# Thirty low parts of split weights: an adding DMA in place of a GpSimd subtraction

## The chip, the cores and the metric

The kernel runs on one core of one Trainium2 chip, in one launch. The metric is the device time of one execution in microseconds (us). The engines are named as the profile names them: PE is the matrix engine (PEld its weight loads), DVE the vector engine, ACT the scalar engine, POOL the GpSimd engine, SP the queue engine that issues most transfers.

## The reference

Two layers of an encoder trunk over 256 tokens of width 2048, all in float32. Each layer is, cut to its core:

```
h = rms_norm(x, norm_mix);  z = h @ w_in          # u, v, q, k, v, mem-q, three branch gates
y_sgu, y_attn, y_mem = spatial gating(z), GQA(z), cross-attention(z, mem)
y = sum_i sigmoid(gate_i) * (branch_i @ w_br_i);  x = x + y @ w_out
a, b = split(rms_norm(x, norm_ffn) @ w_gate_up);  x = x + (silu(a) * b) @ w_down
```

Nearly all of the arithmetic is in matmuls of 256 tokens against float32 weights, 488 units of 1024 KB in the two layers, and each weight is used once.

## The kernel before, in words

**Split matmuls.** PE multiplies in the type float32r, which keeps fewer bits. To come near float32, each weight `w` is split into `w_hi` (w rounded to float32r) and `w_lo = w - w_hi`, and the activations likewise into `a_hi`/`a_lo` or `b_hi`/`b_lo`. A product is three matmuls: hi by `w_hi` (L353), hi by `w_lo` (L354), lo by `w_hi` (L355).

**Halves.** The host lays all weights out as one stream of 1 MB units (128 x 2048 float32), in the order in which PE uses them, and works on *half units* h (128 x 1024, 512 KB), numbered from 0 to 975, 488 a layer. One half is 12 matmuls of 512 columns on PE (two k blocks, two token blocks, three products).

**The pipeline of a half.** SP loads a unit into one of four `raw` slots (`load_unit`), when the unit that was there has been split. ACT writes `w_hi` of the half (L581) into one of four split slots, and waits for that until PE has used half h-4 (`half_used`). Then `w_lo` is made by a subtraction of two SBUF operands: by DVE (L862), or for some halves by POOL (L304). PE waits ahead of the first of its 12 matmuls for the low part of that half: `lo_ready` where DVE makes it, `pool_lo` where POOL does.

**Which halves are POOL's.** `on_pool(h)` is true for every fourth half of a stretch of 60 in each layer: 176, 180, ..., 232 in the first layer and the same plus 488 in the second, 15 a layer and 30 in all. The stretch holds the last column chunk of the gated branches, `w_out`, and the first FFN chunks. In it DVE also turns (transposes) y and x and writes the low parts of activations.

**Order.** Each engine's program is written out by hand; POOL does nothing else in the stretch, and its queue goes through the 15 halves in order. Half 184 is the first of a `chunk(0, *B, halves=2)`, so PE changes there from `a_hi` to `b_hi`, which makes it easy to find in the trace.

Of the kernel before, what the change touches and what calls it, by code (L numbers as in the profile page):

```python
# [4 lines left out]
F32 = mybir.dt.float32  # L5
F32R = mybir.dt.float32r
I32 = mybir.dt.int32
ALU = mybir.AluOpType
# [115 lines left out]
def trunk(nc, weights, x_in, xT_in, mem_in, memT_in, vecs_in, gains_in, sguT_in, rope_in, bias_in, out):  # L124
    with ExitStack() as ctx:
# [4 lines left out]
        def sem(name):  # L130
            return ctx.enter_context(nc.semaphore(name))
# [49 lines left out]
        oT_ps = tr[:, 2:4, :]  # L181
        raw_loaded = [sem(f"raw_loaded{s}") for s in range(RAW_SLOTS)]
        hi_ready, lo_ready, half_used = sem("hi_ready"), sem("lo_ready"), sem("half_used")
        pool_lo = sem("pool_lo")
        taken = [sem(f"taken{i}") for i in range(3)]
        tr_done, tr_free = sem("tr_done"), sem("tr_free")
        op_hi = sem("op_hi")
# [41 lines left out]
        @block.sync  # L229
        def _(sp):  # L230
            stream = weights.rearrange("l u p n -> (l u) p n")

            def load_memory(s):
                kt = slice(s * HALF_KT, (s + 1) * HALF_KT)
                sp.dma_start(memT[:, kt, :], memT_in[:, kt, :]).then_inc(mem_loaded[s], 16)

            def load_unit(u):
                s = u % RAW_SLOTS
                freed = 2 * (u - RAW_SLOTS) + 2
                sp.wait_ge(lo_ready, freed - pool_before(freed))  # L240
                if on_pool(freed - 2):
                    sp.wait_ge(pool_lo, pool_before(freed))
                sp.dma_start(raw[:, s, :], stream[u]).then_inc(raw_loaded[s], 16)
            sp.dma_start(raw[:, 0, 0:COLS], stream[0, :, 0:COLS]).then_inc(raw_loaded[0], 16)
            sp.dma_start(raw[:, 0, COLS:HALF], stream[0, :, COLS:HALF]).then_inc(quarter_loaded, 16)
            for s in range(RAW_SLOTS):
                if s > 0:
                    sp.dma_start(raw[:, s, 0:HALF], stream[s, :, 0:HALF]).then_inc(raw_loaded[s], 16)
                    load_memory(2 * s)
                sp.dma_start(raw[:, s, HALF:], stream[s, :, HALF:]).then_inc(second_loaded[s], 16)  # L250
                if s > 0:
                    load_memory(2 * s + 1)
            for u in range(RAW_SLOTS, DEPTH * N_UNITS):
                if u == MEMROW_UNIT:
                    sp.dma_start(mem_rows, mem_in.rearrange("b (t p) d -> p (b t) d", p=P)).then_inc(memrow_loaded, 16)
                if u == XT_UNIT:
                    sp.dma_start(xT, xT_in).then_inc(xT_loaded, 16)
                if u == X_UNIT:
                    sp.wait_ge(h_ready, NC)
                    sp.dma_start(x[:, :, :], x_in.rearrange("b (t p) d -> p (b t) d", p=P)).then_inc(x_loaded, 16)  # L260
                if u == MEM_UNIT:
                    sp.wait_ge(tr_done, TR_Y0)
                    for s in range(FULL):
                        load_memory(s)
                load_unit(u)
            out_rows = out.rearrange("b (t p) d -> p (b t) d", p=P)
            for c in range(NC - 1):
                sp.wait_ge(x_final, c + 1)
                sp.dma_start(out_rows[:, :, columns(c)], x[:, :, columns(c)]).then_inc(stored, 16)
            sp.wait_ge(x_final, NC)  # L270
            sp.dma_start(out_rows[:, 0, columns(NC - 1)], x[:, 0, columns(NC - 1)]).then_inc(stored, 16)
            sp.wait_ge(x_final, NC + 1)
            sp.dma_start(out_rows[:, 1, D - COLS:D - COLS // 2], x[:, 1, D - COLS:D - COLS // 2]).then_inc(stored, 16)
            sp.wait_ge(stored, 16 * (NC - 1 + TB + 1))


        @block.gpsimd
        def _(pool):
            n = Counts()
            pool.memset(prob_b[:, :, :], 0.0).then_inc(ident_ready, 1)  # L280
            pool.memset(ident[:, :], 0.0).then_inc(ident_ready, 1)
            pool.wait_ge(ident_ready, 2)
            pool.affine_select(out=ident[:, :], in_=ident[:, :], compare_op=ALU.not_equal, fill=1.0,
                               base=0, pattern=[[-1, P]], channel_multiplier=1).then_inc(ident_ready, 1)

            def load_bias(k, layer):
                pool.wait_ge(bias_used, n.at("bias", 1))
                pool.sem_inc(load_step, 1)
                pool.dma_start(bias[:, k % 2, :], bias_in[layer, k:k + 1, :].to_broadcast([P, COLS])  # L289
                               ).then_inc(bias_loaded[k % 2], 16)  # L290
                n.add("bias")

            def scale_head(a):
                pool.wait_ge(inv_ready, n.at("head", 1))
                pool.tensor_tensor(prob(a), prob(a), inv[:, a % 2, :].unsqueeze(2).to_broadcast([P, TB, SEQ]),  # L295
                                   ALU.mult).then_inc(prob_ready, 1)
                n.add("head")

            def split_to(position):
                while n.n.get("half", 0) < position:  # L300
                    h = n.n.get("half", 0)
                    if on_pool(h):
                        pool.wait_ge(hi_ready, h + 1)
                        pool.tensor_tensor(w_lo[:, h % SPLIT_SLOTS, :],  # L304
                                           raw[:, h // 2 % RAW_SLOTS, h % 2 * HALF:(h % 2 + 1) * HALF],
                                           w_hi[:, h % SPLIT_SLOTS, :].bitcast(F32), ALU.subtract
                                           ).then_inc(pool_lo, 1)
                    n.add("half")
            pool.wait_ge(half_used, FULL)
            pool.sem_inc(load_step, 1)  # L310
            pool.dma_start(rope[:, :, :, :], rope_in).then_inc(rope_loaded, 16)
            for layer in range(DEPTH):
                pool.wait_ge(scored, n.at("head", 1))
                pool.sem_inc(load_step, 1)
                pool.dma_start(sguT, sguT_in[layer]).then_inc(layer_loaded, 16)
                pool.dma_start(gains, gains_in[layer].to_broadcast([P, 3 * HD])).then_inc(layer_loaded, 16)
                load_bias(0, layer)
                load_bias(1, layer)
                at = layer * 2 * N_UNITS
                for a in range(N_HEADS):  # L320
                    split_to(at + HEADS_AT + 2 * a + 10)
                    scale_head(a)
                    if a in (3, 7, 11):
                        load_bias(2 + a // 4, layer)
                for k in range(5, N_BRANCH * NC):
                    split_to(at + BIAS_FREE[k - 2] + 1)
                    load_bias(k, layer)
                split_to(at + 2 * N_UNITS)
# [3 lines left out]
        def _(pe):  # L332
            n = Counts()

            def half(acc_i, hi, lo, kt, first, last):
                at = n.at("half")
                slot = at % SPLIT_SLOTS
                for k in range(HALF_KT):
                    if at == 0 and k == 0:
                        pe.wait_ge(first_op, 1)  # L340
                        pe.wait_ge(first_ready, 1)
                    elif k == 0 and on_pool(at):
                        pe.wait_ge(pool_lo, pool_before(at + 1))
                    elif k == 0 or at == 0:
                        pe.wait_ge(lo_ready, at + 1 - pool_before(at + 1))
                    if at == 0 and k == 1:
                        pe.wait_ge(mem_ready, 1)
                    wh = w_hi[:, slot, k * COLS:(k + 1) * COLS]
                    wl = w_lo[:, slot, k * COLS:(k + 1) * COLS]
                    for t in range(TB):  # L350
                        o = acc[acc_i][:, t, :]
                        tok = slice(t * P, (t + 1) * P)
                        pe.matmul(o, hi[:, kt + k, tok], wh, start=first and k == 0, stop=False)  # L353
                        pe.matmul(o, hi[:, kt + k, tok], wl, start=False, stop=False)  # L354
                        mm = pe.matmul(o, lo[:, kt + k, tok], wh, start=False, stop=last and k == HALF_KT - 1)  # L355
                mm.then_inc(half_used, 1)
                n.add("half")
# [206 lines left out]
        def _(act):  # L564
# [6 lines left out]
            def split(halves):  # L571
                for _ in range(halves):
# [6 lines left out]
                    if h >= SPLIT_SLOTS:  # L579
                        act.wait_ge(half_used, h - SPLIT_SLOTS + 1)  # L580
                    act.activation(w_hi[:, h % SPLIT_SLOTS, :], raw[:, slot, part * HALF:(part + 1) * HALF],  # L581
                                   ACT.Copy).then_inc(hi_ready, 1)
                    n.add("half")

            def chunk_done(lead):
# [886 lines left out]
```

## Time and profile before

| what | value |
|---|---|
| time, median of two runs | 2724.76 us (2724.66 and 2724.87) |
| profiled execution: span from first to last instruction | 2722.7 us, 2.1 us under that median |
| PE busy | 2716.4 us of the span |
| DVE, ACT, POOL busy | 1903.3, 1261.4, 119.6 us |
| POOL's weight subtractions | 30, 74.3 us |
| granted TensorE clock | 1.00 throughout |
| moved by DMA | 533.76 MB |

The profiled execution's own time is its span with what lies around it; the 2.1 us between the span and the median of the runs stand for that. In the profile a line such as L354 is the line of the kernel's text. Busy time of matmuls is counted so that overlaps count once; a single matmul's shown duration (389 ns) is longer than the step from one to the next.

### The profile page before, as it was taken

To read this page: it belongs to the slowest core of one execution; us is meant where nothing else is said; L and a number is where in the kernel's file an instruction comes from. 1 tells how busy PE (TensorE), PEld (TensorE's weight loads), DVE (VectorE), ACT (ScalarE), POOL (GpSimd) and SP (SyncE) were. 2 spreads that over 40 slices of the span, in tenths; PEclk is the share of its full clock that TensorE was granted. 3 is DMA by queue.
4 is the path that set the end of the run, shared out by engine and by line. 5 is a ranking of instruction groups with operands and counts; after the bars stand their busy time and mean duration, and the time that the engine had idled before them with its cause. 6 is when DMAs were issued, how large, how long until landed. Compare 5 with 4: busy or idle time off the path is not lost.

```text
span 2722.7 us, 30019 instructions
## 1 busy us (share of the span) xinstructions
PE 2716.4 (100%) x12090; PEld 2251.5 (83%) x12090; DVE 1903.3 (70%) x2515; ACT 1261.4 (46%) x1511; POOL 119.6 (4%) x90
## 2 busy tenths in 40 slices
PE   9999999999999999999999999999999999999999
PEld 7888888888888888888888888888888888888887
DVE  7888566688766576556878885666887665775665
ACT  6555444444444344434454654444454443444443
POOL 0001000122000000000000010001210000000000
PEclk9999999999999999999999999999999999999999
DMA  9554555555555555555555545555555555555553
GB/s 367 193 194 154 188 202 197 201 186 215 185 201 196 191 196 221 197 190 198 189 185 186 195 152 186 203 205 194 185 201 190 197 195 191 196 190 197 184 204 141
DMA packets 77802, 533.76 MB, mean 196 GB/s; under 512 B 8896, under 2 KB 9152, under 8 KB 15072
## 3 DMA queue, kind: packets, MB, share of 16 engines
q1 hardware_dynamic: 74800, 523.67, 53.5%
q0 software_dynamic: 2288, 7.47, 1.0%
q8 instruction: 95, 1.56, 0.2%
q10 hardware_dynamic: 576, 0.71, 0.1%
q14 instruction: 43, 0.35, 0.0%
HBM read 529.72 MB, written 2.10 MB: 195 GB/s over the span
## 4 chain that ended last, share of the span: by engine, by line
PE 97%; DVE 1%; DVEq 0%; ACT 0%; DMA 0%; POOL 0%; issue 0%; ACTq 0%
PE acc L354 32%; PE acc L355 32%; PE acc L353 32%; PE acc L421 1%; DVE w_lo L862 0%; PE tr L433 0%; PE tr L450 0%; PE tr L449 0%; PE tr L451 0%; ACT rows L626 0%; DMA y<-memT_in 0%; ACT w_hi L581 0%; POOL prob_b L295 0%; DVEq L1031 0%; PE acc L483 0%
## 5 line engine op out<-in xcount | busy, mean ns | idle before, releaser
L862 DVE TENSOR_TENSOR w_lo<-raw,w_hi 128x1024 fp32r<-128x1024 f32 x945 | 1162.7, 1235 | 764.0 <-ACT w_hi L581 754.8
L581 ACT ACTIVATE w_hi<-raw 128x1024 fp32r<-128x1024 f32 x975 | 1030.5, 1061 | 1345.1 <-PE acc L355 1341.6
L353 PE MATMUL acc<-w_hi,b_hi 128*128 128x512 f32 x1952 | 761.1, 390 | 0.7 <-DVE b_lo L1081 0.7
L354 PE MATMUL acc<-w_lo,b_hi 128*128 128x512 f32 x1952 | 760.2, 389 | 0.0
L355 PE MATMUL acc<-w_hi,b_lo 128*128 128x512 f32 x1952 | 759.9, 389 | 0.0
L353 PE MATMUL acc<-w_hi,a_hi 128*128 128x512 f32 x1944 | 757.3, 390 | 0.0
L354 PE MATMUL acc<-w_lo,a_hi 128*128 128x512 f32 x1944 | 756.4, 389 | 0.0
L355 PE MATMUL acc<-w_hi,a_lo 128*128 128x512 f32 x1944 | 756.3, 389 | 0.0
L353 PEld LDWEIGHTS acc<-w_hi,b_hi 128*128 128x128 f32 x1952 | 366.9, 188 | 77.5 <-issue 1.4
L355 PEld LDWEIGHTS acc<-w_hi,b_lo 128*128 128x128 f32 x1952 | 366.8, 188 | 76.1
L354 PEld LDWEIGHTS acc<-w_lo,b_hi 128*128 128x128 f32 x1952 | 366.9, 188 | 75.9
L355 PEld LDWEIGHTS acc<-w_hi,a_lo 128*128 128x128 f32 x1944 | 364.9, 188 | 75.7
L353 PEld LDWEIGHTS acc<-w_hi,a_hi 128*128 128x128 f32 x1944 | 364.9, 188 | 75.7 <-DVE w_lo L862 0.2
L354 PEld LDWEIGHTS acc<-w_lo,a_hi 128*128 128x128 f32 x1944 | 364.9, 188 | 75.3
L920 DVE STREAM_TRANSPOSE tr<-rows 32x256 f32<-32x256 f32 x384 | 175.2, 456 | 8.4
L304 POOL TENSOR_TENSOR w_lo<-raw,w_hi 128x1024 fp32r<-128x1024 f32 x30 | 74.3, 2477 | 302.8 <-ACT w_hi L581 302.8
L920 DVE STREAM_TRANSPOSE tr<-x 32x256 f32<-32x256 f32 x160 | 73.0, 456 | 3.4
L295 POOL TENSOR_TENSOR rows<-rows,stats 128x512 f32<-128x512 f32 x12 | 14.4, 1196 | 1125.2 <-DVE stats L1051 1125.2
L1358 DVE SCALAR_TENSOR_TENSOR rows<-acc,stats,rows 128x512 f32<-128x512 f32 x88 | 61.7, 743 | 0.0
L909 DVE STREAM_TRANSPOSE rows<-y 32x256 f32<-32x256 f32 x128 | 55.8, 436 | 2.7 <-ACT w_hi L581 0.5
L1019 DVE TENSOR_TENSOR x<-acc,x 128x1024 f32<-128x1024 f32 x31 | 37.7, 1217 | 0.0
L289 POOL DMA_DIRECT2D bias<-bias_in x24 | 13.1, 547 | 364.8 <-DVEq L1013 364.8
(148 smaller groups left out, 834.5 us busy)
## 6 DMA issues: line engine op xcount, KB each, us to landing
raw<-weights SPq DMA_DIRECT2D x484, 1024.0 KB, 4.8
bias<-bias_in POOLq DMA_DIRECT2D x24, 256.0 KB, 4.5
raw<-weights SPq DMA_DIRECT2D x7, 512.0 KB, 9.1
y<-memT_in SPq DMA_DIRECT2D x14, 256.0 KB, 6.6
rows<-mem_in SPq DMA_DIRECT2D x1, 2048.0 KB, 16.3
x<-xT_in SPq DMA_DIRECT2D x1, 2048.0 KB, 20.7
x<-x_in SPq DMA_DIRECT2D x1, 2048.0 KB, 7.3
out<-x SPq DMA_DIRECT2D x3, 512.0 KB, 7.5
```

Source lines behind the costliest of these rows:

```text
L295: pool.tensor_tensor(prob(a), prob(a), inv[:, a % 2, :].unsqueeze(2).to_broadcast([P, TB, SEQ]), ALU.mult).then_inc(prob_ready, 1)
L304: pool.tensor_tensor(w_lo[:, h % SPLIT_SLOTS, :], raw[:, h // 2 % RAW_SLOTS, h % 2 * HALF:(h % 2 + 1) * HALF], w_hi[:, h % SPLIT_SLOTS, :] ...
L353: pe.matmul(o, hi[:, kt + k, tok], wh, start=first and k == 0, stop=False)
L354: pe.matmul(o, hi[:, kt + k, tok], wl, start=False, stop=False)
L355: mm = pe.matmul(o, lo[:, kt + k, tok], wh, start=False, stop=last and k == HALF_KT - 1)
L421: mm = pe.matmul(scores[:, a % 2, t * SEQ:(t + 1) * SEQ], q_, k_, start=True, stop=True)
L581: act.activation(w_hi[:, h % SPLIT_SLOTS, :], raw[:, slot, part * HALF:(part + 1) * HALF], ACT.Copy).then_inc(hi_ready, 1)
L862: dve.tensor_tensor(w_lo[:, h % SPLIT_SLOTS, :], raw[:, slot, part * HALF:(part + 1) * HALF], w_hi[:, h % SPLIT_SLOTS, :].bitcast(F32), AL ...
L909: last = dve.transpose(to[:, :, :, pq, :], src[:, :, :, part, :])
L920: last = dve.transpose(dst[:, :, :, pq, :], src[:, :, :, part, :])
L1019: last = dve.tensor_tensor(xc, acc[acc_i][:, :, :], xc, ALU.add)
L1358: last = dve.scalar_tensor_tensor(out=rows[:, r, t, :], in0=acc[acc_i][:, t, :], scalar=rs_ffn[:, t:t + 1], in1=rows[:, R_U, t, :], op0=AL ...
```

## The change

The 30 low parts are no longer made by POOL's subtraction. ACT, right behind the `w_hi` of such a half, writes the rounded half a second time, with the sign turned, into `w_lo` (`-w_hi`). POOL then issues a DMA that reads the raw half from HBM once more and adds it to what stands in `w_lo`, so that `w_lo` becomes `w - w_hi`. PE waits for that DMA's completion (it adds 16 to `pool_lo`). SP, which waited for `pool_lo` before it loaded over the raw slot, now waits for `neg_ready`, ACT's second write, since only ACT reads the slot. DVE's halves and PE's instructions stay as they are.

```diff
@@ load_unit, SP
                 if on_pool(freed - 2):
-                    sp.wait_ge(pool_lo, pool_before(freed))
+                    sp.wait_ge(neg_ready, pool_before(freed))
@@ split_to, POOL
                     if on_pool(h):
-                        pool.wait_ge(hi_ready, h + 1)
-                        pool.tensor_tensor(w_lo[:, h % SPLIT_SLOTS, :],
-                                           raw[:, h // 2 % RAW_SLOTS, h % 2 * HALF:(h % 2 + 1) * HALF],
-                                           w_hi[:, h % SPLIT_SLOTS, :].bitcast(F32), ALU.subtract
-                                           ).then_inc(pool_lo, 1)
+                        pool.wait_ge(neg_ready, pool_before(h + 1))
+                        pool.dma_start(w_lo[:, h % SPLIT_SLOTS, :],
+                                       weight_rows[h // 2, :, h % 2 * HALF:(h % 2 + 1) * HALF],
+                                       accum_op=ALU.add).then_inc(pool_lo, 16)
@@ half, PE
                     elif k == 0 and on_pool(at):
-                        pe.wait_ge(pool_lo, pool_before(at + 1))
+                        pe.wait_ge(pool_lo, 16 * pool_before(at + 1))
@@ split, ACT
                     act.activation(w_hi[:, h % SPLIT_SLOTS, :], raw[:, slot, part * HALF:(part + 1) * HALF],
                                    ACT.Copy).then_inc(hi_ready, 1)
+                    if on_pool(h):
+                        act.activation(w_lo[:, h % SPLIT_SLOTS, :], raw[:, slot, part * HALF:(part + 1) * HALF],
+                                       ACT.Copy, scale=-1.0).then_inc(neg_ready, 1)
                     n.add("half")
```

How the instructions stand, on the two engines that change. POOL at the end of the first layer (the 15 rows are the stretch, `bias` and `qT` rows its neighbours), before:

```order
L289 DMA bias<-bias_in 128x512 [waits bias_used] x8
L304 TENSOR_TENSOR w_lo<-raw,w_hi 128x1024 [waits hi_ready] x15
L315 DMA qT<-sguT_in 128x512 [waits scored]
```

and now:

```order
L290 DMA bias<-bias_in 128x512 [waits bias_used] x8
L305 DMA w_lo<-weights 128x1024 [waits neg_ready] x15
L315 DMA qT<-sguT_in 128x512 [waits scored]
```

The 15 computing instructions have become 15 DMA issues at the same place, behind a wait on ACT's second write. ACT around halves 176 and 180 of the first layer (L767 and L770, L762 and L765, L763 and L766 are the same sigmoids under the two files' line numbers), before:

```order
L581 ACTIVATE w_hi<-raw 128x1024 x7
L767 ACTIVATE rows<-rows 128x1024
L581 ACTIVATE w_hi<-raw 128x1024 x17
L762 ACTIVATE rows<-rows 128x1024
L763 ACTIVATE y<-y 128x2x512
```

and now:

```order
L581 ACTIVATE w_hi<-raw 128x1024 x7
L770 ACTIVATE rows<-rows 128x1024
L581 ACTIVATE w_hi<-raw 128x1024 x13
L584 ACTIVATE w_lo<-raw 128x1024
L581 ACTIVATE w_hi<-raw 128x1024 x4
L584 ACTIVATE w_lo<-raw 128x1024
L765 ACTIVATE rows<-rows 128x1024
L766 ACTIVATE y<-y 128x2x512
```

One negated copy stands behind every fourth `w_hi`, ahead of whatever ACT does next.

## Rows read from the trace of the kernel before

**Rows 1.** Page, busy us (share of the span), and the chain by engine.

```profile
PE 2716.4 (100%) x12090; PEld 2251.5 (83%) x12090; DVE 1903.3 (70%) x2515; ACT 1261.4 (46%) x1511; POOL 119.6 (4%) x90
...
PE 97%; DVE 1%; DVEq 0%; ACT 0%; DMA 0%; POOL 0%; issue 0%; ACTq 0%
```

**Rows 2.** Windows: stretch, busy us by engine, PEclk, DMA share, GB/s.

```profile
500.00:670.00 170.00, 170.00 (x752) 140.65 (x751) 133.34 (x190) 83.00 (x102) 39.23 (x19) 1.00 0.54 195
...
1860.00:2030.00 170.00, 170.00 (x752) 140.66 (x751) 133.96 (x190) 83.84 (x102) 37.15 (x15) 1.00 0.52 191
```

**Rows 3.** Timeline of POOL: start us, us, engine line op, [idle before <-releaser].

```profile
518.71 2.41 POOL L304 TENSOR_TENSOR w_lo<-raw,w_hi 128x1024 fp32r<-128x1024 f32 x1 [8.48 <-ACT w_hi L581]
529.59 2.40 POOL L304 TENSOR_TENSOR w_lo<-raw,w_hi 128x1024 fp32r<-128x1024 f32 x1 [8.47 <-ACT w_hi L581]
540.47 2.40 POOL L304 TENSOR_TENSOR w_lo<-raw,w_hi 128x1024 fp32r<-128x1024 f32 x1 [8.48 <-ACT w_hi L581]
```

**Rows 4.** Timeline of PEld where half 184 begins (b_hi).

```profile
535.91 0.19 PEld L355 LDWEIGHTS acc<-w_hi,a_lo 128*128 128x128 f32 x1
536.13 0.19 PEld L353 LDWEIGHTS acc<-w_hi,b_hi 128*128 128x128 f32 x1
```

**Rows 5.** Line L304: duration ns min/median/max, first and last start us.

```profile
L304 POOL TENSOR_TENSOR w_lo<-raw,w_hi x30: 2391/2402/3116, 507.8 to 2016.1; 128x1024 fp32r<-128x1024 f32 x30
```

**Rows 6.** Timeline of ACT around half 184, then around half 200.

```profile
528.46 1.06 ACT L581 ACTIVATE w_hi<-raw 128x1024 fp32r<-128x1024 f32 x1 [1.72 <-PE acc L355]
531.12 1.06 ACT L581 ACTIVATE w_hi<-raw 128x1024 fp32r<-128x1024 f32 x1 [1.60 <-PE acc L355]
...
571.98 1.06 ACT L581 ACTIVATE w_hi<-raw 128x1024 fp32r<-128x1024 f32 x1 [1.72 <-PE acc L355]
575.52 1.06 ACT L778 ACTIVATE b_hi<-rows 128x1024 fp32r<-128x1024 f32 x1 [2.48 <-DVE rows L909]
```

**Rows 7.** DMA issues: out<-in, queue, xcount, KB each, median us to landing.

```profile
raw<-weights SPq DMA_DIRECT2D x484, 1024.0 KB, 4.8
bias<-bias_in POOLq DMA_DIRECT2D x24, 256.0 KB, 4.5
...
x<-x_in SPq DMA_DIRECT2D x1, 2048.0 KB, 7.3
...
qT<-sguT_in POOLq DMA_DIRECT2D x2, 256.0 KB, 6.0
```

**Rows 8.** Tile bias on POOL: issue ns min/median/max, then time to landing.

```profile
L289 POOL DMA_DIRECT2D bias<-bias_in x24: 536/536/579, 33.5 to 1829.4; - x24
...
DMA to landing us min/median/max: 3.4/4.5/12.9
```

**Rows 9.** Timeline of SP: the loads issued around half 184.

```profile
528.88 0.33 SPq L243 DMA_DIRECT2D raw<-weights  x1
...
533.53 0.33 SPq L243 DMA_DIRECT2D raw<-weights  x1
```

**Rows 10.** Timeline of DVE: half 185, then around half 215.

```profile
532.28 1.23 DVE L862 TENSOR_TENSOR w_lo<-raw,w_hi 128x1024 fp32r<-128x1024 f32 x1 [1.60 <-ACT w_hi L581]
...
614.00 1.23 DVE L862 TENSOR_TENSOR w_lo<-raw,w_hi 128x1024 fp32r<-128x1024 f32 x1
615.26 1.88 DVE L920 STREAM_TRANSPOSE tr<-x 32x256 f32<-32x256 f32 x4
617.15 3.01 DVE L862 TENSOR_TENSOR w_lo<-raw,w_hi 128x1024 fp32r<-128x1024 f32 x1
```

**Rows 11.** Page, groups of L581 and L862: busy us, mean ns, idle before, its releaser.

```profile
L862 DVE TENSOR_TENSOR w_lo<-raw,w_hi 128x1024 fp32r<-128x1024 f32 x945 | 1162.7, 1235 | 764.0 <-ACT w_hi L581 754.8
L581 ACT ACTIVATE w_hi<-raw 128x1024 fp32r<-128x1024 f32 x975 | 1030.5, 1061 | 1345.1 <-PE acc L355 1341.6
```

More of the change, by code:

```diff
@@ L183, in trunk @@
         hi_ready, lo_ready, half_used = sem("hi_ready"), sem("lo_ready"), sem("half_used")
-        pool_lo = sem("pool_lo")
+        neg_ready, pool_lo = sem("neg_ready"), sem("pool_lo")
         taken = [sem(f"taken{i}") for i in range(3)]
@@ L279, in _ @@
             n = Counts()
+            weight_rows = weights.rearrange("l u p n -> (l u) p n")
             pool.memset(prob_b[:, :, :], 0.0).then_inc(ident_ready, 1)
```

## The prediction, made before the changed kernel ran

> **What bounds the kernel now.** I read the page's busy line and chain first [rows 1]: PE is busy 2716.4 of the 2722.7 us span and holds 97% of the chain that ended last, so only what makes PE wait, or stop waiting, moves the end. Next the windows over the two stretches with POOL's halves [rows 2]: PE is busy in all 170 us of each, at a granted clock of 1.00, its higher level (2.4 GHz). So in the stretches where the change acts there is no wait to remove; it can only add some. DVE is busy 133 of 170 us there, ACT 83, the DMA engines half of the time.
>
> Then one half in detail, half 184, which PE's change from `a_hi` to `b_hi` marks. PE loads its first weights at 536.13 [rows 4]; the low part must be there by then. ACT begins `w_hi` at 528.46 [rows 6], released by PE, which had just freed the split slot, so it can't begin earlier. POOL starts at 529.59 and ends at 531.99 [rows 3]. PE needs the result at 536.13: 4.14 us of margin. The starts 518.71, 529.59 and 540.47 are 10.88 us apart, so a half takes PE 2.72 us, and the idle of 8.47 to 8.48 us before each, ended by ACT, shows that the pattern repeats. All 30 subtractions took 2391 to 3116 ns [rows 5]; even the longest leaves about 3.4 us. So POOL's subtraction costs PE nothing today.
>
> **What the change takes away.** 30 POOL subtractions, 2.4 us each, all inside that margin: nothing on the path. One side effect is a gain for DVE: at 617.15 a DVE subtraction took 3.01 us where its neighbour took 1.23 [rows 10], while POOL's subtraction of half 216 must have been running (half 184's at 529.59 plus 8 times 10.88 is 616.6). DVE gets back up to 1.8 us there. Half 215 starts 31 times 2.72 us after 536.13, at 620.45, and DVE ended at 620.16, so PE did not wait even then. Worth nothing, since PE does not wait.
>
> **What it adds on ACT.** 30 negated copies of the size of `w_hi`, 1061 ns by L581's mean [rows 11]: 32 us, 16 per stretch beside 83 of 170 us busy. Half 184's copy would run from 529.52 to 530.58, before PE releases ACT for half 185 (start at 531.12 [rows 6]), so the next `w_hi` is not late. Where ACT has other work behind such a half, as behind half 200 (571.98), it then waited 2.48 us for DVE [rows 6], and the copy fits into that wait. Cost: nothing; if that cover were gone, each copy could make ACT's next work, and DVE and PE behind it, late by 1.06 us, 32 us in all at most.
>
> **SP's queue.** The raw slot's release moves from POOL's end to ACT's second write. The load at 533.53 [rows 9] goes out behind DVE's subtraction of the odd half of that unit, which ended at 532.28 + 1.23 = 533.51 [rows 10]; POOL had ended at 531.99. So no load moves. A load that the added traffic delays has cover: it serves a half eight later, some 20 us on, and ACT's idle ahead of `w_hi` is ended by PE in 1341.6 of 1345.1 us [rows 11], not by loads.
>
> **What it adds between ACT and PE.** The low part now exists when the DMA has landed. The budget: POOL can issue when the copy is done, 1.06 us after its start of before, 529.59 + 1.06 = 530.65, and PE wants it at 536.13. That leaves **5.48 us from issue to landing**. Each us beyond is a stall of PE, and none of the 30 makes up for another: ACT's next halves wait for PE again.
>
> No row shows a DMA that adds, so its landing time L is bounded. The nearest rows: loads of 1024 KB land in 4.8 us and one of 2048 KB in 7.3 us [rows 7], so 1024 KB cost 2.5 us and 512 KB 1.25 us of moving. POOL's own DMAs of 256 KB land in 3.4 us at best and 4.5 us in the median [rows 8]; less 0.62 us of moving, POOL's fixed part is 2.8 us, and meeting a load costs 1.1 us. Meeting one is likely half of the time, by the DMA share of 0.54 [rows 2]; around half 184 loads go out at 528.88 and 533.53 [rows 9], and the new DMA falls between. I charge 0.6 us.
> - If adding costs no more than copying: L = 2.8 + 1.25 + 0.6 = 4.65 us, no stall.
> - If each element is moved twice (HBM and the old `w_lo` are both read): L = 2.8 + 2.5 + 0.6 = 5.9 us, a stall of 0.4 us.
> - If the adder halves the speed once more: L = 2.8 + 5.0 + 1.1 = 8.9 us, a stall of 3.4 us.
>
> I take the middle one, since both operands have to be fetched by the same engines. The Trainium skill (Collectives: The Full Stack, "The bandwidth ceiling: the fold count and why AG ≠ RS ≠ AR") says that a reducing transfer reaches half the rate of a copying one because it has two sources to read; no run here shows it yet, and by it the moving part would be an estimated 2.5 us, as in the middle case.
>
> **Sum.** 30 x 0.4 = 12 us on the profiled execution: 2722.7 + 12 = 2734.7 of span, with the 2.1 us between span and median 2736.8: **2737 us**, 0.4% up. About 2% (54 us) is what a measurement of this kernel can tell from no change, or 1.8 us for each of the 30. The forecast case is thus "no change that can be told", with stalls between 0.1 and 1.8 us each, 2728 to 2779 us.
>
> **The rivals.**
> 1. *The transfer is hidden* (L up to 5.5 us): 2725 us. For it: POOL's best landing of 3.4 us [rows 8] leaves 2.1 us for another 256 KB and the adding; in many of the 30 places the DMA may run between two loads. Against: the two operands. The Trainium skill (DMA: Bandwidth & Descriptors, "Anatomy of one DMA — SWDGE (gpsimd) path") prices a DMA from this queue at 2.0 us plus its bytes at 436 GB/s, an estimated 3.2 us for 512 KB and 4.4 us for twice that, hence no stall; the trace's 3.4 to 4.5 us for half the bytes [rows 8] speak for a larger fixed part, so I go by the rows. Chance 0.30.
> 2. *The adding DMA becomes PE's wait, at 30 places* (slower). Mechanism: the DMA engines add at about a quarter of the copying rate. It decides from L = 5.48 + 1.82 = 7.3 us on. Price at L = 8.9: 30 x 3.4 = 103 us, 2828 us. For it: qT's 256 KB from the same queue took 6.0 us in the median [rows 7], and bias up to 12.9 [rows 8], both where several POOL DMAs stood in a row. Against: the 30 stand alone, 10.88 us apart. Chance 0.32.
> 3. *ACT's copies make DVE's work late*: up to 32 us as above, 2757 us at most. Against: ACT waits before nearly every `w_hi` [rows 11], and DVE gets time back [rows 10]. Chance 0.02.
> 4. *A real gain*: PE has nothing to give back in the stretches [rows 2]. Chance 0.01.
>
> The forecast itself has 0.35.
>
> **Numbers.** Faster 0.01; within 2%: 0.35 + 0.30 + 0.02 = 0.67; slower 0.32. The range runs from rival 1, 2722 with some run to run difference, to a little past rival 2's price, 2835; about 0.15 is left out, in which each DMA lands later than 9 us.
>
> **What would show it.** Right: in the changed trace POOL's 30 rows are DMA issues with a landing near 6 us, PE's idle before L353 in the two stretches sums to 5 to 50 us in 30 pieces released by a DMA, and outside these stretches nothing moves. Wrong on the fixed part: packets start later than the issue and bias rows suggest. Wrong on the adding: landing above 7.3 us with PE waiting for it 30 times. Rival 1: PE busy in all 170 us as now. Rival 3: PE's waits are ended by DVE, not by a DMA. A lower granted clock in the stretches would be a cost that I did not count.

## The result, and the profile after

The changed kernel took 2750.72 us (2749.18 and 2752.25), the one before 2724.76: a ratio of 1.0095, 95% interval 1.0066 to 1.0125. That is 26 us more: the interval lies clear of 1, but under the 2% bound of the forecast, so "no change that can be told" by its own words; inside the range, at twice the 12 us that the forecast charged. The profiled execution spans 2747.4 us, 24.7 more than before.

Busy us and the chain by engine, from the page of the changed kernel; they answer to [rows 1].

```profile
PE 2724.4 (99%) x12090; PEld 2250.8 (82%) x12090; DVE 1888.9 (69%) x2515; ACT 1288.5 (47%) x1541; POOL 71.7 (3%) x90
...
PE 92%; DMA 3%; ACT 1%; DVE 1%; issue 1%; DVEq 0%; POOL 0%; SPq 0%; ACTq 0%; POOLq 0%
```

The chain now holds a DMA share of 3%. Who made PE wait, in total us, times and longest us (the list of PE's waits of more than 0.15 us, changed kernel):

```profile
PE acc L353 <- DMA w_lo<-weights: 15.1, 12, 3.6
...
PE acc L353 <- DVE b_lo L897: 1.2, 1, 1.2
```

The new DMA is there 12 times, not 30, and once with 3.6 us. The line's own view tells why (duration ns min/median/max, first and last start us; then who ended POOL's idle, and the time to landing):

```profile
L305 POOL DMA_DIRECT2D w_lo<-weights x30: 848/871/908, 509.2 to 2041.9; - x30
...
  ACT w_lo L584: 374.8, 30
...
DMA to landing us min/median/max: 5.3/5.5/9.3
```

The median landing of 5.5 us is just at the budget, but the slowest took 9.3. The windows of the two stretches, which answer to [rows 2] and are a little longer since the stretches have grown:

```profile
500.00:690.00 190.00, 180.53 (x779) 145.87 (x778) 129.82 (x192) 99.34 (x119) 15.37 (x19) 0.99 0.74 224
1870.00:2050.00 180.00, 174.14 (x748) 140.22 (x747) 125.86 (x188) 96.53 (x116) 12.99 (x15) 0.99 0.74 225
```

PE is idle 190.00 - 180.53 = 9.5 and 180.00 - 174.14 = 5.9 us, 15.3 in all, and was idle 0 before. Its matmuls also take longer: 180.53/779 = 0.2317 and 174.14/748 = 0.2328 us each, against 170.00/752 = 0.2261 before. That is 779 x 0.0057 + 748 x 0.0067 = 9.4 us. Together 24.7 us, the whole growth of the span. The DMA share went from 0.54 to 0.74.

**Where the 9.3 us come from.** The 11th of the 30 (half 216), in the changed kernel, engines POOL, SP and PE:

```profile
623.90 0.87 POOL L305 DMA_DIRECT2D w_lo<-weights  x1 [11.04 <-ACT w_lo L584]
...
624.37 0.33 SPq L243 DMA_DIRECT2D raw<-weights  x1
...
629.27 0.39 PE L355 MATMUL acc<-w_hi,b_lo 128*128 128x512 f32 x1
633.29 0.47 PE L353 MATMUL acc<-w_hi,b_hi 128*128 128x512 f32 x1 [3.63 <-DMA w_lo<-weights]
```

A 1024 KB load went out 0.47 us behind the adding DMA, and its packets came first all the same: in the DMA records a load's first packet starts 0.96 us after SP's issue, and the first packet of the adding DMA starts 3.57 us after its issue, where it is 1.55 to 1.61 in 21 of the 30. Over all 30, the places split cleanly. Where SP issued a load between 1.7 us before POOL's issue and 0.9 us after, landing took 6.0 to 9.3 us: 10 places, whose gaps in PE's work sum to 16.2 us. In the other 20 it took 5.3 to 5.7 us, with gaps of 0 to 0.5 us that sum to 2.7. (These gaps are taken from step to step: from the start of one matmul to the start of the next, less the usual 0.227 us.) Among the other nine of the 10, the delay has two forms. Where the load was issued 1.3 to 1.7 us ahead (six places), the adding DMA's first packet came late, 2.5 to 2.9 us after its issue, and landing took 6.0 to 7.0. Where the load was issued 0.69 to 0.86 us behind (three places), the first packet came at 1.57 us as usual, but the load's packets ran beside the rest, and landing took 6.8 to 8.1.

**A second price.** Behind that longest stall the granted clock fell (windows of the changed kernel, columns as in [rows 2]):

```profile
634.00:637.40 3.40, 3.40 (x11) 2.59 (x11) 1.05 (x3) 0.00 (x0) 0.00 (x0) 0.60 0.84 304
```

11 matmuls in 3.40 us where 15 fit before. The trace has two such stretches of 3.41 us at the lower level (1.2 GHz), behind the two longest gaps (3.8 and 2.6 us), and none behind the next (1.85 us). They cost half of 3.41 us each, 3.4 us of the 9.4. Some 3.6 us more of the 9.4 are waiting that the windows book as busy: the profile shows the last matmul ahead of a gap for its 0.39 us where the step is 0.227, so the gaps sum to 15.3 us in the windows and to 18.9 from step to step. The 2.4 us that are left fit the first matmuls behind a wait, which took longer (0.47 against 0.39 us here).

### The profile page after: what moved, and what is told of

Its sections match the earlier page's. It is cut to its first block, busy times and chain, and to the rows that moved or that the text cites. A ratio compares the mean times of both kernels' runs of the same rounds, so it can differ in the third digit from the quotient of the medians.

```text
span 2747.4 us, 30049 instructions
## 1 busy us (share of the span) xinstructions
PE 2724.4 (99%) x12090; PEld 2250.8 (82%) x12090; DVE 1888.9 (69%) x2515; ACT 1288.5 (47%) x1541; POOL 71.7 (3%) x90
## 4 chain that ended last, share of the span: by engine, by line
PE 92%; DMA 3%; ACT 1%; DVE 1%; issue 1%; DVEq 0%; POOL 0%; SPq 0%; ACTq 0%; POOLq 0%
PE acc L353 30%; PE acc L354 30%; PE acc L355 30%; DMA w_lo<-weights 3%; ACT w_hi L581 1%; PE acc L421 1%; DVE w_lo L865 0%; ACT w_lo L584 0%; PE tr L433 0%; DMA raw<-weights 0%; PE tr L450 0%; PE tr L451 0%; PE tr L449 0%; ACT rows L629 0%; POOL prob_b L296 0%
## 5 line engine op out<-in xcount | busy, mean ns | idle before, releaser
L581 ACT ACTIVATE w_hi<-raw 128x1024 fp32r<-128x1024 f32 x975 | 1030.9, 1061 | 1355.0 <-PE acc L355 1351.7
L305 POOL DMA_DIRECT2D w_lo<-weights x30 | 26.2, 872 | 374.8 <-ACT w_lo L584 374.8
L584 ACT ACTIVATE w_lo<-raw 128x1024 fp32r<-128x1024 f32 x30 | 31.3, 1042 | 0.0
```

The lines of the kernel that those rows point to most:

```text
L305: pool.dma_start(w_lo[:, h % SPLIT_SLOTS, :], weight_rows[h // 2, :, h % 2 * HALF:(h % 2 + 1) * HALF], accum_op=ALU.add).then_inc(pool_lo, 16)
L584: act.activation(w_lo[:, h % SPLIT_SLOTS, :], raw[:, slot, part * HALF:(part + 1) * HALF], ACT.Copy, scale=-1.0).then_inc(neg_ready, 1)
```

## The experiments

In each, the times are against runs of the kernel before on the same chip, 2724.4 to 2724.5 us.

**1. The copies without the DMA.** The change with POOL's subtraction put back:

```diff
-                        pool.dma_start(w_lo[:, h % SPLIT_SLOTS, :], weight_rows[...], accum_op=ALU.add).then_inc(pool_lo, 16)
+                        pool.tensor_tensor(w_lo[:, h % SPLIT_SLOTS, :], raw[...], w_hi[...], ALU.subtract).then_inc(pool_lo, 1)
```

> Theory A (PE waits only for what the adding DMA lands beyond a budget of about 5.4 us, and it lands beyond it where a weight load is in flight): ACT's 30 negated copies and POOL's later start alone fit in the 4.14 us of margin that POOL's subtraction had, less 1.06 us of copy and some 0.4 us of semaphore: 2725 us, PE idle in the stretches 0. Rival B (the second pass on ACT and the longer chain of semaphores make the stalls): 2740 us or more, with PE waiting for POOL 30 times.

Measured: 2725.28 us, ratio 1.0003 (0.9994 to 1.0012). In the stretches PE waits for neither POOL nor ACT. Its list has two waits for DVE's `w_lo` there that the changed kernel's does not have:

```profile
PE acc L353 <- DVE w_lo L865: 0.6, 2, 0.3
```

One is at half 215: POOL's subtraction, back again, made DVE's take 3.02 us, and DVE had begun it 0.56 us later than in the kernel before. So ACT's 30 copies and the longer chain of semaphores cost no more than 0.6 us of waiting here; rival B is out.

**2. The DMA without the addition.**

```diff
-                                       accum_op=ALU.add).then_inc(pool_lo, 16)
+                                       ).then_inc(pool_lo, 16)
```

> The DMA overwrites w_lo with the raw weights instead of adding them, so the output is not the reference's; bytes, queue, order and waits are those of the change. Theory A with the addition as the size of the transfer: data packets of 4 KB take about 159 ns, as plain ones did before, not 328; landing at about 4.1 us in the quiet places, stalls left only at the worst collisions with loads: 2725 to 2730 us. Rival C (the fixed part of POOL's DMA or the loads, not the addition, hold it up): landing stays at 5 us or more, 2743 us or more.

Measured: 2730.14 us, 1.0020 (1.0011 to 1.0029), at the upper end of the expectation. The DMA's line:

```profile
L305 POOL DMA_DIRECT2D w_lo<-weights x30: 530/530/547, 509.4 to 2023.0; - x30
...
DMA to landing us min/median/max: 4.0/4.3/6.6
```

A 4 KB packet took 174 ns in the DMA records, 328 with the addition. So the addition costs 1.2 us of landing (5.5 against 4.3) and 0.34 us of issue, and some 20 of the 26 us. The 6.6 us at worst is at half 184, where a load went out 1.3 us ahead of the DMA.

**3. The negated copy first.** ACT's two passes change places, so POOL issues sooner; PE waits for the high part too.

```diff
+                    if on_pool(h):
+                        act.activation(w_lo[...], raw[...], ACT.Copy, scale=-1.0).then_inc(neg_ready, 1)
                     act.activation(w_hi[...], raw[...], ACT.Copy).then_inc(hi_ready, 1)
-                    if on_pool(h):
-                        act.activation(w_lo[...], raw[...], ACT.Copy, scale=-1.0).then_inc(neg_ready, 1)
```

> ACT writes the negated copy ahead of the high part, so POOL issues 1.06 us sooner; PE also waits for the high part, which is long there. Theory A: each stall shrinks by 1.0 us. Of the 30 stalls in the changed kernel's trace (18.9 us, of which the eight longest are 3.8, 2.6, 1.85, 1.7, 1.5, 1.4, 1.3, 0.9) about 7 us are left, with one stretch of halved clock (1.7 us): 2734 us, between 2728 and 2739. Rival D (PE is held by the engines being short of DMA time, or by DVE, wherever POOL issues): 2745 us or more.

Measured: 2743.69 us, 1.0074 (1.0061 to 1.0087): 7 us better than the change, not 17. Half 184, in this kernel's trace (POOL, SP, PE):

```profile
529.74 0.87 POOL L305 DMA_DIRECT2D w_lo<-weights  x1 [9.98 <-ACT w_lo L583]
...
529.56 0.33 SPq L243 DMA_DIRECT2D raw<-weights  x1
...
538.39 0.47 PE L354 MATMUL acc<-w_hi,b_hi 128*128 128x512 f32 x1 [2.13 <-DMA w_lo<-weights]
```

Being earlier moved the issue to just behind a load: 0.18 us here, where the changed kernel's load at the same place was 1.34 us ahead. The first packet then came 4.47 us after the issue, and the landing 8.5. Eight of the 30 landed at 7.7 to 8.5 us, the other 22 at 5.4 to 6.5, inside the larger budget. So the expectation was wrong in taking each place's landing as given: it depends on where in the loads' rhythm the issue falls, and that is what the edit moved.

**4. The loads held.** SP waits for the landing before it issues either neighbouring load.

```diff
                 if on_pool(freed - 2):
-                    sp.wait_ge(neg_ready, pool_before(freed))
+                    sp.wait_ge(pool_lo, 16 * pool_before(freed))
+                if on_pool(freed):
+                    sp.wait_ge(pool_lo, 16 * pool_before(freed + 1))
```

> SP holds the two weight loads next to each adding DMA until that has landed; nothing else is changed. Theory A, with loads in flight as the cause of the late landings: all 30 land at 5.3 to 5.5 us, no stall is over 0.3 us, the clock stays at 1.00: 2728 us, between 2726 and 2733. Rival E (the late landings come from something else, such as DVE's traffic or POOL's own descriptor work): landings up to 9 us remain, 2745 us or more. Rival F (the held loads come late for ACT): ACT waits for loads, and the time is over 2751 us.

Measured: 2732.54 us, 1.0028 (1.0016 to 1.0039).

```profile
L307 POOL DMA_DIRECT2D w_lo<-weights x30: 851/872/908, 508.8 to 2025.3; - x30
...
DMA to landing us min/median/max: 5.3/5.5/7.5
```

28 of 30 landed at 5.3 to 5.7 us, and the clock stayed at its higher level. That is 18 of the 26 us, and shows the loads in flight as the cause of the late landings. (Experiment 2 took away 20 of the same 26. The two shares overlap, since a stall is only what lies beyond the budget, and either edit brings most landings under it.) Of the 8 us that remain, 2.6 are the stalls behind the two late landings, 7.5 and 6.1 us, and 3.5 are gaps of up to 0.4 us at the other 28.

The landing of 7.5 us was not foreseen. No load was in flight any more; the DMA records show an instruction load of 16 KB (1.0 us) and one of 8 KB just ahead of the adding DMA's first packets, and its last seven packets came one behind the other up to 7.2 us, when all others had ended by 5.1. That an instruction load on one DMA engine did it is likely, but not shown: in the same trace such a load of 16 KB began 1.18 us after the issue of another adding DMA, which landed at 5.4 us.

**5. Both at once** (the edits of 3 and 4).

> Both at once: the negated copy first, and the two neighbouring loads held until the adding DMA has landed. Theory A' (landing is 5.3 to 5.6 us when no load is ahead of the DMA on the engines, and up to 9 us when one is; PE stalls by what goes beyond the budget): the budget is about 6.4 us and every quiet landing fits, so PE waits only where an instruction load delays one engine: 2726 us, between 2725 and 2728. Rival D (being earlier only brings a new collision, as it did with the copy first alone, where the time was 2743.7): 2732 us or more.

Measured: 2724.83 us, 1.0004 (0.9995 to 1.0013). The window of the first stretch:

```profile
500.00:690.00 190.00, 190.00 (x840) 157.29 (x839) 137.11 (x200) 106.22 (x126) 15.40 (x19) 1.00 0.77 240
```

PE is busy throughout at a DMA share of 0.77, higher than the change's 0.74. So the DMA engines were not short of time; the order and the time of arrival had made the cost. The one stall left of the DMAs is 0.3 us in the second stretch, at a landing of 6.9 us, beside a weight load and not, as expected, beside an instruction load.

**6. A late issue.** Experiment 4 with POOL also waiting until PE has used half h-2:

```diff
                         pool.wait_ge(neg_ready, pool_before(h + 1))
+                        pool.wait_ge(half_used, h - 1)
```

> Loads held as before; POOL issues later, only when PE has used half h-2, that is one half (2.72 us) ahead of PE's need. Landing stays 5.4 to 5.6 us, the budget falls to some 2.3 us, so all 30 stalls are some 3.2 us. If a us beyond the budget costs a us and no more: 2725 + 96 = 2821 us. If each such stall also brings 3.4 us at the halved clock, as after the two longest stalls of the changed kernel: 30 x 1.7 = 51 us more, 2872 us, and the mean granted clock of the stretches near 0.75 to 0.85.

Measured: 2885.22 us, 1.0586 (1.0572 to 1.0601). PE's waits in it:

```profile
PE acc L356 <- DMA w_lo<-weights: 103.6, 30, 3.8
```

and its windows:

```profile
500.00:750.00 250.00, 197.73 (x761) 156.79 (x760) 128.15 (x191) 97.55 (x118) 15.40 (x19) 0.90 0.54 165
1940.00:2190.00 250.00, 198.72 (x729) 156.91 (x728) 124.81 (x188) 95.39 (x115) 13.03 (x15) 0.85 0.51 155
```

All 30 landed at 5.3 to 5.6 us and all 30 stalled, by 3.5 us each. A matmul took 197.73/761 = 0.260 and 198.72/729 = 0.273 us against 0.226: 26 + 34 = 60 us more, of which some 5 are again the 0.16 us of waiting per stall that the windows book as busy. So 104 us of waiting brought some 55 us of slower running. The clock was the second case expected, a little dearer: by the granted clock of 0.90 and 0.85, 2 x (0.10 + 0.15) x 250 = 125 us were at the lower level, 4.2 us for each stall and not 3.4.

**7. The same raw half, added from SBUF** (loads held as in 4).

```diff
-                                       weight_rows[h // 2, :, h % 2 * HALF:(h % 2 + 1) * HALF],
+                                       raw[:, h // 2 % RAW_SLOTS, h % 2 * HALF:(h % 2 + 1) * HALF],
```

> Loads held; the DMA adds the raw half from SBUF, where it still stands, and not from HBM. If the doubled packet time (328 ns for 4 KB against 159) is the adding itself, with two operands fetched by one engine: packets and landing stay (5.3 to 5.6 us), 2730 to 2735 us. If reading HBM a second time is what costs: landing under 4.8 us, no stall, 2726 us.

Measured: 2724.91 us, 1.0003 (0.9994 to 1.0012), and

```profile
L307 POOL DMA_DIRECT2D w_lo<-raw x30: 847/870/910, 508.6 to 2018.2; - x30
...
DMA to landing us min/median/max: 4.5/4.5/5.8
```

Neither case as written: a packet takes as long (340 ns against 328), so the longer packet comes with the addition and not with HBM; but landing is 1.0 us shorter. From HBM (experiment 4, its undisturbed places) the 16 packets that start first take 0.79 us in the mean and up to 1.5, the others 0.34, and between packets there are gaps of some 0.4 us in all for each of the 16 DMA engines. From SBUF the first 16 take 0.34 us too and the gaps are next to nothing: first packet at 1.45 us and, 8 packets for each engine, 8 x 0.34 = 2.7 us behind it make 4.2, against 5.1 to 5.2 for the last packet's end from HBM.

**8. Two DMAs of half the columns**, PE waiting for the second only ahead of the second k block.

```diff
+                        for k in range(HALF_KT):
+                            pool.dma_start(w_lo[:, ..., k * COLS:(k + 1) * COLS], weight_rows[...],
+                                           accum_op=ALU.add).then_inc((pool_lo, pool_lo_2)[k], 16)
```

> The change with the adding DMA cut in two of 512 columns each, PE waiting for the first ahead of the half's first k block and for the second 1.36 us later; loads as in the change. If the moving of bytes is what lands late: the first lands near 4 us in quiet places, the second near 5.4 against a budget of 6.8; only the worst collisions stall, by some 1.3 us less: 2735 us, between 2728 and 2742. If the fixed part or the number of packets is what costs (twice the issues, rows of 2 KB): no better than the change, 2748 us or more.

Measured: 2765.65 us, 1.0154 (1.0140 to 1.0168), worse than the change.

```profile
L306 POOL DMA_DIRECT2D w_lo<-weights x60: 862/904/1274, 509.1 to 2059.7; - x60
...
DMA to landing us min/median/max: 3.9/5.7/10.5
```

In quiet places the first DMA landed at 3.9 to 4.6 us, as hoped. But 512 KB in 2 KB rows are 256 packets instead of 128, of 178 ns each, so the pair is longer on the engines. The second one landed up to 11 us after the first one's issue, also at places that had been quiet, where a load goes out some 2.7 us behind the first issue; and PE waited 18 times. Whether the smaller packets made it so, or the second issue, 0.5 us behind the first, was not shown apart.

No version beats the kernel before. Experiments 5 and 7 equal it, and that is the best that can be had: PE has no wait there to give back.

## Why the prediction was right in kind and short in size

1. *PE is the bound, there is nothing to gain.* Right: every version at its best is back at 2725 us.
2. *POOL's subtraction costs nothing today; its end gives DVE time back, worth nothing.* Right: DVE's longest subtraction fell from 3008 to 1923 ns, its busy time by 14 us, and nothing came of it.
3. *ACT's copies cost nothing.* Right within 0.6 us (experiment 1). A start of the DMA on POOL was not charged: the first copy ended at 507.66 + 1.04 = 508.70 and the first issue began at 509.15, 0.45 us behind. The semaphore is not what takes that time, since in experiment 1 the subtraction began 0.09 us behind its copy. ACT gave a part back, as the copy starts 0.96 us after `w_hi` does and not 1.06. In all the issue comes 2.45 us after the start of `w_hi` where the prediction has 2.19, and the 5.48 us shrink by some 0.3.
4. *SP's loads do not move.* Right about their cause, and beside the point: how the loads stand to the new DMA was the question.
5. *Budget of 5.48 us.* Right within 0.3 us: in the changed kernel landings of 5.3 to 5.5 us leave PE gaps of 0 to 0.1 us in most places.
6. *Landing of 5.9 us (2.8 fixed, 2.5 for moving both operands, 0.6 for meeting a load).* The median is 5.5. The first two terms were right: undisturbed landings were 5.3 to 5.5 us where 2.8 + 2.5 = 5.3, and 4.0 to 4.1 without the addition (experiment 2) where 2.8 + 1.25 = 4.05. A 4 KB packet takes 328 ns with the addition against 174 for the same DMA without it, nearly twice. The Trainium skill (Collectives: The Full Stack, "The bandwidth ceiling: the fold count and why AG ≠ RS ≠ AR") gives two sources to read, and not the adding, as the reason why a collective that reduces reaches half the rate of one that copies. Experiment 7 fits that, since the time of a packet stays when the source moves into SBUF, but no run here tells a second read from the adding itself. On the other side, the Trainium skill (DMA: Bandwidth & Descriptors, "Anatomy of one DMA — SWDGE (gpsimd) path") would have given an estimated 4.4 us for twice the bytes; the trace shows 5.5, and the measurement decides.
7. *The term that was mis-sized is the 0.6 us for meeting a load.* I spread 1.1 us over a DMA share of one half, as if each DMA met half a load. The runs show two kinds of places: 20 where it is next to nothing, 10 where it is 0.6 to 3.8 us. A mean of landings hides that a stall is what lies beyond the budget: the 20 below it give nothing back to the 10 above it. The forecast's 30 x 0.4 = 12 us was 20 small gaps and 10 large ones, 18.9 us. That the sum came out on the right side owes something to luck: with the measured median of 5.5 us in place of 5.9 the same sum gives next to no stall, as it has no term for the 10 places.
8. *The clock.* I named it as a cost not counted. It was one: 3.4 us in two stretches, behind the two longest stalls.
9. *The slow rival* needed landings above 7.3 us throughout. Three of 30 were above it. Its mechanism, an adder at a quarter of the copying rate, is not there: the packet's time no more than doubles.

## What to carry to other kernels

Where a transfer takes an engine's place ahead of a bound engine, compare its landing with its budget place by place, with the issue times of the other transfers beside it: an average landing at the budget still stalls wherever another load starts just before. Moving the issue earlier may only move it into the next load; ordering the loads behind it (4) and issuing earlier (3) together removed the cost, each alone only a part (18 and 7 of the 26 us). And the longest stalls of PE cost more than their own length here, because the granted clock fell behind them.

## What was not expected of the hardware

- A DMA from POOL's queue that was issued 0.47 us ahead of SP's load of 1024 KB started behind it: issue to first packet 3.57 us in the trace of the changed kernel, against 1.6 us alone. This was seen at one place; loads 0.69 to 0.86 us behind did not keep the first packet back.
- An adding DMA costs POOL 871 ns to issue, a plain one of the same rows 530 ns (experiment 2).
- An instruction load can stand beside a late landing: in experiment 7 two of the 30 landed at 5.8 us instead of 4.5, each with a 16 KB instruction load of 0.9 us beside it, one packet of 1.6 to 1.7 us instead of 0.34, and the last four packets one behind the other. PE's wait ends with the last packet of all. In experiment 4 one landing beside such a load was not late (5.4 us), so when it delays a DMA stays open.
